# Finer FFN ticks and a stated rate for every stage that runs beside them

### Which function is being tuned?

```python
def layer(x, xc):                       # x: latent, xc: context; the same weights for both
    x = x + 0.5 * mod[2] * swiglu(modulated_norm(x, ...), w_gate, w_up, w_down)     # first FFN, 1024 -> 2816 -> 1024
    p = modulated_norm(x, ...) @ w_in                                               # one projection
    q, k, v = ...                                                                   # attention heads
    r, v, kk, decay, a, k_dir, g = rwkv_prep(token_shift(p[...]), ...)              # inputs of the scans
    o_na = na_attention(q, k, v, kc, vc, rpb)
    o_rw = rwkv_out(rwkv_bidir(...))                                                # S_t from S_(t-1), both ways
    x = x + mod[5] * merge_branches(p, o_na, o_rw) @ w_out
    x = x + 0.5 * mod[8] * swiglu(modulated_norm(x, ...), ...)                      # second FFN
    return rmsnorm(x)

def swiglu(h, wg, wu, wd):
    return (silu(h @ wg) * (h @ wu)) @ wd
```

### What does the change do?

An FFN round gets 24 ticks in place of 16. A tick of the gate or up product holds two of the eight contraction tiles in place of three, three and two, and a tick of the down product holds one output tile in place of two. The FFN of one block then has 264 ticks, not 176. The pairing in turn is replaced: each stage has `rate(n)`, the number of FFN ticks that follow its tick `n`; it may be 0 or broken. The scan gets two empty ticks ahead of its work (`SETTLE`). What is computed stays the same.

```diff
 def side_by_side(behind, front):
-    for _ in zip_longest(chain(*behind), chain(*front)):
+    front, due = chain(*front), 0
+    for task, program in behind:
+        for n, _ in enumerate(program):
+            due += task.rate(n)
+            while due >= 1:
+                next(front, None)
+                due -= 1
+    for _ in front:
         pass
...
# Task (KeepOwn and all tasks that do not say otherwise)
+    def rate(self, n):
+        return 1
# Norm
+    def rate(self, n):
+        n -= self.lead
+        return 1 if n < 0 else 1.5 if n < 4 else 3 if n < 8 else 2
# Ffn
-    length = 6 * 2 * FF_ROUNDS + 4 * FF_ROUNDS
+    length = (4 * FF_STEPS + KT) * FF_ROUNDS
...
                 for kt in range(KT):
                     mm = three(pe, self.bank(q), whi[:, n % FF_RING, kt], wlo[:, n % FF_RING, kt], self.hi[:, kt],
                                self.lo[:, kt], kt == 0, kt == KT - 1)
-                    if kt in (2, 5):
+                    if kt % (KT // FF_STEPS) and kt < KT - 1:
                         yield
...
-                if o % 2:
-                    yield
+                yield
# Project
+    def rate(self, n):
+        n -= self.LEAD
+        return 2 if n < 0 else 0 if n < self.v0 else 1
# Inputs
+    def rate(self, n):
+        if n < self.first + 5:
+            return 2
+        return 5 if n < self.first + 11 else 4
# Scan (two ticks longer)
+    def rate(self, n):
+        return 3 if n < SETTLE else 0.9
```

More of the change, by code:

```diff
@@ L1 @@
 from contextlib import ExitStack
-from itertools import chain, zip_longest
+from itertools import chain
 import numpy as np
@@ L483 @@
 FF_RAW, FF_RING = 3, 4
+FF_STEPS = 4
 FF_UNITS = 2 * FT + FF_YS
@@ L510, in ffn_split_at @@
         out.append(ffn_piece(g, 4))
-    if label == "y.1" and 0 < g < FF_ROUNDS or label == "g1.0" and g == 0:
+    if label == "y.2" and 0 < g < FF_ROUNDS or label == "g1.0" and g == 0:
         out.append(ffn_piece(g, 5))
-    if label in ("g1.0", "g1.2") and g + 1 < FF_ROUNDS:
+    if label in ("g1.0", "g1.3") and g + 1 < FF_ROUNDS:
         out.append(ffn_piece(g + 1, 0 if label == "g1.0" else 1))
@@ L520, in ffn_split_at @@
         out.append(ffn_piece(g, 3))
-    if last and label in ("y.1", "y.2"):
-        out.append(FF_PIECES + (0 if label == "y.1" else 1))
+    if last and label in ("y.2", "y.4"):
+        out.append(FF_PIECES + (0 if label == "y.2" else 1))
     return out
-ADA_LABELS = ("g0.2", "u0.1", "u0.2", "g1.2", "u1.1", "u1.2")
+ADA_LABELS = ("g0.2", "u0.1", "u0.3", "g1.2", "u1.1", "u1.3")
 def ada_at(g, label):
@@ L538, in ffn_labels @@
         if g < FF_ROUNDS:
-            for label in ("g0.0", "g0.1", "g0.2", "u0.0", "u0.1", "u0.2"):
-                yield g, label
+            for n in range(2 * FF_STEPS):
+                yield g, f"{'gu'[n // FF_STEPS]}0.{n % FF_STEPS}"
         if g:
-            for label in ("y.0", "y.1", "y.2", "y.3"):
-                yield g, label
+            for n in range(KT):
+                yield g, f"y.{n}"
         if g < FF_ROUNDS:
-            for label in ("g1.0", "g1.1", "g1.2", "u1.0", "u1.1", "u1.2"):
-                yield g, label
+            for n in range(2 * FF_STEPS):
+                yield g, f"{'gu'[n // FF_STEPS]}1.{n % FF_STEPS}"
 FF_ORDER = []
@@ L763, in dve @@
             if label[0] == "y":
-                for o in range(2):
-                    added(KT * (g - 1) + 2 * int(label[2]) + o)
+                added(KT * (g - 1) + int(label[2]))
             if label == "y.1" and g < FF_ROUNDS or label == "g1.1" and g == 0:
@@ L771, in dve @@
                 self.ada.product(dve, ada_at(g, label))
-            if self.ada and g == FF_ROUNDS and label == "y.3":
+            if self.ada and g == FF_ROUNDS and label == "y.7":
                 self.ada.finish(dve)
@@ L1620 @@
 DRAIN = 2 * AFTER_STEP + 1
+SETTLE = 2
 class Scan(Task):
@@ L1641, in __init__ @@
         self.i0, self.i1 = group.i0, group.i1
-        self.length = 2 * STEPS * group.n + LAG + DRAIN
+        self.ticks = 2 * STEPS * group.n + LAG + DRAIN
+        self.length = SETTLE + self.ticks
+    def rate(self, n):
+        return 3 if n < SETTLE else 0.9
     def now(self, n):
@@ L1731, in pool @@
         self.inputs_done(pool)
-        for n in range(self.length):
+        yield from idle(SETTLE)
+        for n in range(self.ticks):
             for p, i, s, b in self.now(n):
@@ L2681, in _ @@
                     for behind, front in windows:
-                        side_by_side([t.paced(t.sp(sp)) for t in behind], [t.paced(t.sp(sp)) for t in front])
+                        side_by_side([(t, t.paced(t.sp(sp))) for t in behind], [t.paced(t.sp(sp)) for t in front])
                 @block.gpsimd
@@ L2686, in _ @@
                     for behind, front in windows:
-                        side_by_side([t.paced(t.pool(pool)) for t in behind], [t.paced(t.pool(pool)) for t in front])
+                        side_by_side([(t, t.paced(t.pool(pool))) for t in behind], [t.paced(t.pool(pool)) for t in front])
                 @block.scalar
@@ L2691, in _ @@
                     for behind, front in windows:
-                        side_by_side([t.paced(t.act(act)) for t in behind], [t.paced(t.act(act)) for t in front])
+                        side_by_side([(t, t.paced(t.act(act))) for t in behind], [t.paced(t.act(act)) for t in front])
                 @block.vector
@@ L2696, in _ @@
                     for behind, front in windows:
-                        side_by_side([t.paced(t.dve(dve)) for t in behind], [t.paced(t.dve(dve)) for t in front])
+                        side_by_side([(t, t.paced(t.dve(dve))) for t in behind], [t.paced(t.dve(dve)) for t in front])
                 @block.tensor
@@ L2701, in _ @@
                     for behind, front in windows:
-                        side_by_side([t.paced(t.pe(pe)) for t in behind], [t.paced(t.pe(pe)) for t in front])
+                        side_by_side([(t, t.paced(t.pe(pe))) for t in behind], [t.paced(t.pe(pe)) for t in front])
         Phase.last = set()
```

### What does the profiler show before the change?

One profiled execution on the slowest core, in us unless ns is written; L12 is line 12 of the kernel. 1 busy time (PEld: TensorE's weight loads), 2 busy tenths in 40 slices (PEclk: granted clock), 3 DMA queues, 4 the chain that ended last, 5 costly groups with the idle time before them and its releaser, 6 DMA issues. The chain is left out here.

```text
span 2430.1 us, 29208 instructions; the slowest of 8 cores (2379.8 to 2430.1 us)
## 1 busy us (share of the span) xinstructions
PE 1976.5 (81%) x11693; PEld 1709.4 (70%) x11693; DVE 1280.6 (53%) x1956; ACT 890.1 (37%) x1403; POOL 249.6 (10%) x244
## 2 busy tenths in 40 slices
PE   7399999989999599969968699978847567774787
PEld 3178888778898598969967588878835356663565
DVE  0277767662226856545347866643216834434675
ACT  0452222252225444445324443433214533322464
POOL 3210000020000211011022211000002111001000
PEclk9699999987888799989988899999756757676799
DMA  7455655434332122224541122224351000008783
GB/s 229 130 175 176 203 199 186 143 95 152 109 117 79 61 70 70 88 69 152 157 124 52 61 81 68 72 68 137 123 171 35 18 1 1 6 1 282 256 300 113
DMA packets 95670, 281.46 MB, mean 116 GB/s; under 512 B 8336, under 2 KB 43184, under 8 KB 87856
## 3 DMA queue, kind: packets, MB, share of 16 engines
q1 hardware_dynamic: 95536, 279.60, 35.3%
HBM read 265.64 MB, written 13.93 MB: 115 GB/s over the span
## 5 line engine op out<-in xcount | busy, mean ns | idle before, releaser
L208 PE MATMUL banks<-h_lo,ffn_w_hi 128*128 128x512 f32 (+2 forms) x1056 | 399.7, 379 | 39.8 <-DVE h_lo L457 39.3
L210 PE MATMUL banks<-h_hi,ffn_w_hi 128*128 128x512 f32 (+2 forms) x1056 | 383.6, 363 | 0.0
L209 PE MATMUL banks<-h_hi,ffn_w_lo 128*128 128x512 f32 (+2 forms) x1056 | 382.7, 362 | 0.0
L599 DVE TENSOR_TENSOR ffn_w_lo<-ffn_raw,ffn_w_hi 128x1024 fp32r<-128x1024 f32 x198 | 248.7, 1263 | 193.6 <-ACT ffn_w_hi L594 193.0
L594 ACT CAST ffn_w_hi<-ffn_raw 128x1024 fp32r<-128x1024 f32 x198 | 205.9, 1048 | 157.4 <-PE banks L210 153.1
L208 PEld LDWEIGHTS banks<-h_lo,ffn_w_hi 128*128 128x128 f32 x1056 | 204.1, 193 | 62.7 <-DVE h_lo L457 40.7
L752 DVE SCALAR_TENSOR_TENSOR x_x<-banks,kept_gate,x_x 128x256 f32<-128x256 f32 (+2 forms) x352 | 180.6, 546 | 128.0 <-PE banks L210 125.0
L208 PE MATMUL banks<-ffn_a_lo,ffn_w_hi 128*128 128x512 f32 (+2 forms) x528 | 199.5, 378 | 40.4 <-DVE ffn_a_whole L738 20.2
L209 PEld LDWEIGHTS banks<-h_hi,ffn_w_lo 128*128 128x128 f32 x1056 | 204.1, 193 | 20.8 <-issue 2.5
L210 PEld LDWEIGHTS banks<-h_hi,ffn_w_hi 128*128 128x128 f32 x1056 | 203.0, 192 | 15.4
L1042 DVE TENSOR_TENSOR proj_w_lo<-proj_raw,proj_w_hi 128x1024 fp32r<-128x1024 f32 x63 | 76.8, 1224 | 222.9 <-ACT proj_w_hi L999 222.8
(11 more groups left out here) (385 smaller groups left out, 3849.5 us busy)
## 6 DMA issues: line engine op xcount, KB each, us to landing
ffn_raw<-in_w_ffn_dram SPq DMA_DIRECT2D x198, 512.0 KB, 4.0
late_w<-in_w_ada_late_dram SPq DMA_DIRECT2D x64, 512.0 KB, 5.1
own_w_raw<-in_w_gu_dram SPq DMA_DIRECT2D x22, 1024.0 KB, 6.2
proj_raw<-in_w_rw_dram SPq DMA_DIRECT2D x35, 512.0 KB, 4.3
ada_ada_w<-in_w_ada_dram SPq DMA_DIRECT2D x6, 2048.0 KB, 9.2
own_w_raw<-in_w_down_dram SPq DMA_DIRECT2D x11, 1024.0 KB, 6.1
own_w_raw<-in_w_gate_dram SPq DMA_DIRECT2D x8, 1024.0 KB, 22.0
proj_raw<-in_w_k_dram SPq DMA_DIRECT2D x12, 512.0 KB, 4.2
```

What stands on the lines that cost most here:

```text
L208: pe.matmul(out, whi, alo, start=start, stop=False)
L209: pe.matmul(out, wlo, ahi, start=False, stop=False)
L210: return pe.matmul(out, whi, ahi, start=False, stop=stop)
L599: dve.tensor_tensor(self.lo[:, n % FF_RING], self.raw[:, n % FF_RAW], self.hi[:, n % FF_RING].bitcast(F32), ALU.subtract).then_inc(self.k. ...
```

### How fast was the old version?

| | before |
|---|---|
| median of 3 runs | 2416.11 us (2411.0 to 2568.56) |
| the profiled execution | 2431.87 us, span 2430.1 us |
| TensorE busy | 1976.5 us (81%) |
| VectorE busy | 1280.6 us (53%) |
| ScalarE busy | 890.1 us (37%) |
| GpSimd busy | 249.6 us (10%) |
| cores, shortest to longest | 2379.8 to 2430.1 us |

### What was predicted before the run?

TensorE was taken to set the pace almost everywhere, so only its holes could be won. Inputs minus 51 us, norms minus 20 and scans plus 24 gave net minus 47 to 50: 2367 us, range 2325 to 2405.

### What happened to the run time?

Slower: a run takes 1.2% more time than it did.

The change made the kernel slower, by less than 2%: 2450.43 us against 2413.56 us in the same series, a ratio of 1.012 with a 95% interval of 1.0068 to 1.0171. The prediction was 2367 us, with 2325 to 2405 as the range.

The account below looks back on a forecast made before the run.

Parts of the forecast that it names:

- The sum: Over the stages beside an FFN: inputs minus 51 us, norms minus 20, scans plus 24; net minus 47 to 50 us.
- The inputs stages: First and second inputs stage: more FFN work cuts TensorE's idle 31 + 48 us to 28, minus 51; VectorE becomes the limit.
- The norms: Third block's norm (17 us idle) and the norm at 530 to 560 (13): idle 30 us falls to 10, minus 20.
- The scans: Two scans beside an FFN: less filler per tick, 12 us more on each, plus 24, mostly waiting for VectorE and ScalarE.
- The projection "costs nothing": Projection beside an FFN: taking FFN from it costs nothing, since alone it keeps TensorE 99% busy.
- The strongest way to the other side: Thin filler loosens both scans (25% idle), 40 us each; VectorE saturates, inputs win nothing: 2440 us. Slower by over 2%: 0.07.

### Why was the prediction wrong?

**The main cause, which the prediction did not name: the rates are applied to the attention.** The sum went through the windows with an FFN and took for granted that the last window, with the attention in front, stays as it was. But `rate` belongs to the stage behind and not to the pair. The third inputs stage asks for 2, then 5 and 4 ticks per tick of its own, numbers meant for FFN ticks of six matmuls, and gets attention ticks, of which five make a whole head of some 16 us. 23 ticks at 2 are 46, so all 45 attention ticks are used up in the first 23 of its 33. The stage went from 162.6 to 226.5 us, the scan behind it from 207.1 to 186.5: a loss of 43 us, on the mean of the cores. That the loss comes from here was shown from both sides: with the new rates in the last window only, the kernel before took 41 us more (1.017 of its time), and with the last window put back (and its scan's two empty ticks left out) the changed kernel took 0.998 of the time before, against 1.012 as changed.

**Why so much.** An attention head is a chain over three engines. When two attention ticks follow each tick of the inputs, VectorE stands in the head's waits (12.08 and 8.55 us in the last head) with too little inputs work between them: it was 25% busy for 169 us. Afterwards the part of the inputs in which VectorE has most to do ran with nothing beside it, 59 us with TensorE 31% busy. Spread evenly over the stage, the same eight heads cost only 9.5 us, and the crowding 35.3 us more. Of these some 24 are added idle time of TensorE and some 12 added busy time for the same matmuls, of which 79% ran at the lower clock level and not 62%. How the 24 us divide between the waits in the heads and the part behind them was not tried. Work that is written behind a wait stood behind it. For TensorE the Trainium skill states this order ("TensorE: Matmul & The Clock Gate", Part 2, "Step-by-step: what each phase is for", step 1: only weight loads are pulled ahead, the matmuls stay in program order). The trace agrees: the last head's transposes had their operand at 1910.34 us and started at 1911.78, behind matmuls of the inputs that are written ahead of them and had waited for ScalarE until 1910.87.

**The inputs stages: right in kind, forecast too large.** Forecast was that 79 us of idle TensorE fall to 28, minus 51 us, with VectorE as the limit. They fell from 72.5 to 34.5 us on the mean of the cores, minus 38. VectorE was 77% busy in either stage, and in the second, on core 5, 23 us of TensorE's idle time ended with a result of VectorE's share of the FFN. In the first stage TensorE itself was 93% busy.

**The norms: forecast too large.** Forecast was minus 20 us. Idle time fell by 12.4: by 8.5 between the first FFN and the first projection and in the two norms behind the first scan (24.9 to 16.4), and by 3.9 in the last 30 us of the first FFN, which the forecast had counted with the norms (8.4 to 4.5). Even with FFN work beside them the two norms behind the scan leave holes: TensorE is busy for 22.64 us of 30 in one stretch there.

**The scans: right.** Forecast was plus 24 us of idle time through thinner filler; it was plus 25.7 (20.0 to 45.7), mostly in short waits for VectorE.

**The projection "costs nothing": nearly.** With less filler the idle time of the two projections rose by 5.3 us (7.4 to 12.7).

**The fineness of the ticks had no term at all, and it needed one.** The idle times above add up to minus 19 us, not minus 47, and 13 us of time were won by the last FFN addition, some 4 of them through two cores that had run at a lower clock before. In the series of the other runs the same windows had won only 2.7 us by that mark. There, with the finer ticks, the old share of FFN per stage and no empty ticks ahead of the scans, the kernel took 1.010 of the time before, and was 29 us behind at the mark. So against this kernel the rates and the empty ticks together won about 31 us (1665.9 to 1634.4), two thirds of the 47 forecast, and the finer ticks gave nearly all of it back. That the two simply add is not shown, as no run had the new rates with the coarse ticks in the FFN windows. How the loss of the finer ticks divides, beyond the 12 us in the norms' stage, was not tried.

**The strongest way to the other side was the wrong one.** The prediction named scans that run loose and inputs in which nothing is won, 2440 us. The time, 2450 us, came near that number by another road: the scans lost only what the sum had given them, and the inputs won three quarters of theirs. The nearness is luck.

### What carries over to other kernels?

A rate between two instruction streams belongs to the pair. When one is set for a stage, look up every list that this stage is paired with, and count there how many ticks of it are used up by when: here one multiplication (23 times 2 against 45) shows that the attention is gone before the stage's heavy part. Filler that is a chain of waits (a softmax head) was cheap here only when thin and even (9.5 us against 45 when crowded). Filler that is mostly TensorE work (an FFN) could be crowded where TensorE had holes, and closed half of them in the inputs stages (72.5 to 34.5 us). But moving filler from one stage to another wins only the difference of their holes, since the stage that gives it up opens new ones (26 us in the scans here). And cutting filler finer is not free: with the old shares it cost 1% of the time.

### What did the runs show of the hardware?

In the kernel before, the granted clock in the first projection differed by core: 0.80 and 0.81 on cores 4 and 5, and 0.97 or 0.98 on the other six. Core 5's row, before and after (from and to, length, busy us of TensorE, its weight loads, VectorE, ScalarE and GpSimd, then the granted clock, the DMA share and GB/s):

```profile
559.00:714.00 155.00, 151.50 (x712) 135.57 (x713) 39.71 (x41) 38.87 (x73) 0.00 (x0) 0.81 0.38 115
```

```profile
569.00:685.00 116.00, 109.73 (x564) 95.44 (x564) 28.22 (x28) 29.64 (x60) 0.00 (x0) 0.96 0.41 118
```

This is neither of the two levels of 1.2 and 2.4 GHz but a steady 0.8125 in between: core 5's record has it for 144 us without a break. The Trainium skill has a peak-current limit that takes a whole die to 13/16 of the clock once three of its cores run dense matmuls ("TensorE: Matmul & The Clock Gate", Part 1, "Seeing it yourself"). 0.8125 is that number, but the trace does not agree on the rest: cores 6 and 7 of the same die have no such stretch in their records, and all eight cores ran the middle of the first FFN (200 to 480 us) at 1.00, with TensorE 99% busy or more. Core 5 was 19 us behind the mean at the last FFN addition before, and 2 us after, so a comparison of core 5 alone would have shown a gain of 29 us there where the mean of the cores has 13.

In the series of the experiments the first FFN ended at 578.9 us and not at 548.3 with the same instructions (the run with the rates in the last window alone): the granted clock from 100 us to there was 0.86 on the mean of the cores, against 0.96 in the profile of the kernel before. The clock there went to and fro between 1.00 and 0.8125 on all eight cores, and in pairs: from 200 to 260 us cores 0 and 1 had the same stretches (15.2 us at 0.8125, then 5 to 6 at 1.00), cores 4 and 5 others (32.5 us, then 5). Over the whole run the lower of the two came to 411 and 428 us on cores 0 and 1, 358 and 348 on 2 and 3, 526 and 526 on 4 and 5, 472 and 475 on 6 and 7. Every ratio above compares kernels of one series.

In the 169 us in which all eight heads were crowded, the granted clock on core 5 was 0.56, the lower level for most of the time, with TensorE 60% busy. An attention matmul of 512 columns took some 1070 ns at that level and some 590 at the upper one. Its median was 1061 ns before and after alike, so the median hides that over the whole stage more matmuls ran at the lower level after the change (81% against 58%).
